# Two tables of a Fourier stage, kept outside the stage and loaded by the stage before it

## The chip, the cores and the metric

The kernel runs on one core of a Trainium2 chip. The metric is the device time of one execution in microseconds (us), as the median of the runs shown; lower is better. A core has TensorE (matrix products; PE in the profile, its weight loads PEld), VectorE (DVE), ScalarE (ACT), GpSimd (POOL) and SyncE (SP), which here only issues transfers. The engines run side by side and wait for one another by semaphores; transfers (DMA) are carried by sixteen DMA engines.

## The reference

A token mixer of three branches with gates, then a second block over 1040 tokens (16 prepended ones and 1024): a hybrid mixer and a mixture of 64 experts, all in 32-bit floats. The change lies in the hybrid mixer:

```
proj = hn @ w_in
f_in, qkv, z, ab, gate_f, gate_d = jnp.split(proj, points, axis=-1)
fg = f_in.reshape(bsz, seq_len, N_FGROUPS, FGROUP_DIM).astype(jnp.float32)
f_mix = jnp.real(jnp.fft.fft2(fg, axes=(1, 3), norm="ortho")).astype(h.dtype)
qkv = jax.nn.silu(depthwise_conv_centred(qkv, conv_w))
q, k, v = jnp.split(qkv, [QK_WIDTH, 2 * QK_WIDTH], axis=-1)
g_f = -jnp.exp(a_log_f.astype(jnp.float32)) * jax.nn.softplus(a_f + dt_bias_f.astype(jnp.float32))
```

`f_in` has four groups of 128 channels. Each is transformed over its 1040 tokens and its 128 channels. `q`, `k` and `v` of eight heads of 128 channels are convolved over the tokens with five taps, and `q` and `k` are normalised. `g_f` and `g_b` are decays of a recurrence that comes later.

## The kernel before

`build` calls the stages one after the other; at the end of each, `Stage.give_back` frees its semaphores and joins all engines in a barrier, so a stage's transfers and products start only when the one before has ended on every engine. In each stage every engine has a program of its own, written out by hand; its instructions run in that order, and an instruction that waits holds up all behind it on its engine.

A projection is spread over several stages: `Projection` keeps the normalised tokens in SBUF (`in2_h_hi_sb`, `in2_h_lo_sb`), and a `Stretch` of it gives a stage's engines tiles of 128 output columns to work on beside their own work. A tile's weights are loaded by SP (`load`, L252), split in a high and a low part by VectorE (`split`, L260 and L262), multiplied by TensorE (`product`, L272: 72 products a tile, of three kinds) and stored by ScalarE (`store`, L284). Two places for the weights are taken in turn.

**The heads' stage**, `heads_qkv` (tiles `qkv_`), runs over eight heads, two to a turn, with three tiles of the projection beside each head. SP loads two small constants (`ones`, `eps`, L1825 and L1826), then head by head `x` (L1833: 3 x 128 rows of 1040 tokens, 1.6 MB) and its taps (L1834), and the tiles' weights. TensorE begins with tile 0, whose weights are there and split already. VectorE convolves: `q` in five passes over `x` (L1864 and L1861), then the split of tile 1, then `k` in five passes, the split of tile 2, and `v`. TensorE takes tile 1 when it is split:

```
                        if q:
                            tiles.split(v, g, TPH * u + q)
                        if q == 0:
                            v.wait_ge(ld[u], g * 32 + 32)
```

**The Fourier stage**, `fourier_and_decays` (tiles `four_`), comes right behind. It needs two tables: `chan` (128 x 256, 0.13 MB: cosines and sines over the channels) and `fold` (87 partitions of 4 x 3 x 261 numbers, 12,528 bytes each: the cosines and sines over the tokens, folded to a quarter). For each of the four groups of channels `g`:

- SP loads the group (`load_group`, L2022, 0.53 MB into one of two places; groups 2 and 3 wait until the place was read).
- VectorE folds it (`fold_group`, L2148 to L2159).
- TensorE multiplies by `chan` (`channels`, L2061, 24 products), ScalarE copies the three results out (`take_channels`, L2101).
- TensorE multiplies by `fold` (`tokens`, L2075, 24 products in four sums), ScalarE copies the sine sums (`take_sines`, L2108), VectorE puts the output together (`take_tokens`, four additions, L2170 to L2174), ScalarE stores it.

TensorE's order is `channels(0)`, `channels(1)`, `tokens(0)`, `channels(2)`, `tokens(1)`, some transposes, `channels(3)`, `tokens(2)`, `tokens(3)`. Beside it VectorE and ScalarE compute the decays from nine small loads (`a`, `b`, `par`, `dirs`, `cmask`, `ident`, L2027 to L2033), and their order on VectorE is `fold_group(0)`, two steps of the decays, `fold_group(1)`, a wait for ScalarE's exponential and logarithm, eight more steps of the decays (L2184 to L2192), `take_tokens(0)`, `fold_group(2)`, `take_tokens(1)`, `fold_group(3)`, and what is left. ScalarE takes `take_channels(0)` ahead of that exponential. In the kernel before TensorE waits for `chan` at the start of its program and for `fold` at the start of `tokens(0)`:

```
            t.wait_ge(cst, 16)
...
                else:
                    t.wait_ge(fold_ld, 16)
```

Of the kernel before, what the change touches and what calls it, by code (L numbers as in the profile page):

```python
# [15 lines left out]
F32 = mybir.dt.float32  # L16
I32 = mybir.dt.int32
F32R = mybir.dt.float32r
# [5 lines left out]
P = 128  # L24
D = 1024
KT = D // P
# [4 lines left out]
LEN = SEQ + N_META  # L31
# [18 lines left out]
HEADS = 8  # L50
# [3 lines left out]
Z_AT = QKV_AT + 3 * HEADS * DK  # L54
AB_AT = Z_AT + HEADS * DK
GF_AT = AB_AT + 4 * HEADS
IN2 = GF_AT + 2 * D
ROWS = 104
# [3 lines left out]
FOLD = LEN // 4 + 1  # L62
FOLD_R = FOLD // 3
# [1719 lines left out]
                dve.wait_ge(lg_rdy, n_tiles)  # L1783


def heads_qkv(nc, p2T, taps_d, ones_d, eps_d, qT_d, kT_d, vT_d, tiles):


    with ExitStack() as ctx:
        st = Stage(nc, ctx, "qkv")  # L1790
# [6 lines left out]
        ones = st.sb("ones", [P, P])  # L1797
# [9 lines left out]

        bank = st.ps("bank", [P, 2, 512])
        cst = st.sem("consts_loaded")
        ld = st.sems("head_loaded", PER)  # L1810
        x_used = st.sem("x_used")
        zero = st.sem("padding_zeroed")
# [10 lines left out]
        @block.sync  # L1823
        def _(sp):
            sp.dma_start(ones[:, :], ones_d).then_inc(cst, 16)  # L1825
            sp.dma_start(eps[:, :], eps_d).then_inc(cst, 16)  # L1826
            with sp.Fori(0, HEADS // PER) as g:
                for u in range(PER):
                    if u:
                        tiles.load(sp, g, TPH * u)  # L1830

                    sp.wait_ge(x_used, PER * g + u + 1)
                    sp.dma_start(x[:, u, :, pad:pad + N], src[ds(g * (PER * P) + u * P, P), :, :]).then_inc(ld[u], 16)  # L1833
                    sp.dma_start(taps[:, u, :, :], tp[ds(g * (PER * P) + u * P, P), :, :]).then_inc(ld[u], 16)  # L1834
                    for n in range(1, TPH):
                        tiles.load(sp, g, TPH * u + n)
                tiles.load(sp, g, tiles.per)

        @block.vector
        def _(v):  # L1840
# [108 lines left out]
            tiles.end_store(a_)  # L1949


def fourier_and_decays(nc, p2T, chan_d, fold_d, yfT, alog_d, dtb_d, dirs_d, chunk_mask_d, ident_d, gc_d, tot_d, etot_d, sc_d):

# [1 line left out]
    with ExitStack() as ctx:  # L1957
        st = Stage(nc, ctx, "four")
        N, H, Q = LEN, LEN // 2, LEN // 4
        G = F_W // P  # L1960
        FC = FOLD // FOLD_R
        chan = st.sb("chan", [P, 2, P])
        fold = st.sb("fold", [FOLD_R, 4, FC, FOLD])
        f = st.sb("f", [P, 2, N])
        sums = st.sb("sums", [P, 2, 2, H + 1])
        x = st.sb("folded", [P, 2, 4, FOLD])
# [5 lines left out]
        dirs = st.sb("dirs", [HD, 2])  # L1972
        cmask = st.sb("cmask", [HD, N])
        ident = st.sb("ident", [P, P])
# [15 lines left out]
        bank = st.ps("bank", [P, 8, 512])  # L1990
        Z_B, Y_B, D_B = 0, 3, 7
        CE, CO, SE, SO = range(4)
        cst = st.sem("cosines_loaded")
        fold_ld = st.sem("folded_tables_loaded")
        f_ld = st.sems("group_loaded")
        summed = st.sem("group_summed")
        folded = st.sem("group_folded")
# [19 lines left out]
        @block.sync  # L2017
        def _(sp):
            def load_group(g):
                if g >= 2:  # L2020
                    sp.wait_ge(summed, 2 * (g - 1))
                sp.dma_start(f[:, g % 2, :], p2T[g * P:(g + 1) * P, :]).then_inc(f_ld[g % 2], 16)  # L2022

            load_group(0)
            sp.dma_start(chan[:, :, :], chan_d.rearrange("p (m c) -> p m c", m=2)).then_inc(cst, 16)
            for d in range(2):
                sp.dma_start(a[8 * d:8 * d + 8, :], rows[0, d]).then_inc(ld, 16)  # L2027
                sp.dma_start(b[8 * d:8 * d + 8, :], rows[1, d]).then_inc(ld, 16)
            sp.dma_start(par[:, 0:1], alog_d).then_inc(ld, 16)
            sp.dma_start(par[:, 1:2], dtb_d).then_inc(ld, 16)  # L2030
            sp.dma_start(dirs[:, :], dirs_d).then_inc(ld, 16)
            sp.dma_start(cmask[:, :], chunk_mask_d.broadcast_to([HD, N])).then_inc(ld, 16)
            sp.dma_start(ident[:, :], ident_d).then_inc(ld, 16)  # L2033
            load_group(1)
            sp.dma_start(fold[:, :, :, :], fold_d).then_inc(fold_ld, 16)
            load_group(2)
            load_group(3)
            sp.wait_ge(dv, 9)
            sp.dma_start(tot_d, tot[:, :]).then_inc(tt, 16)
            sp.dma_start(gc_d, gc[:, :]).then_inc(stored, 16)  # L2040
            sp.wait_ge(tt, 16)
            sp.dma_start(totb[:, :, :].rearrange("p h c -> p (h c)"),
                         tot_d.rearrange("(a h) c -> a (h c)", a=1).broadcast_to([P, HD * NCH])).then_inc(tb, 16)
            sp.wait_ge(ac, 7)
            sp.dma_start(etot_d.rearrange("(a h) c -> a (h c)", a=1), etot[0:1, :, :].rearrange("p h c -> p (h c)")).then_inc(stored, 16)
            sp.wait_ge(dv, 15)
            sp.dma_start(sc_d.rearrange("h t k -> t h k"), tok[:, :, :, :].rearrange("t h k c -> t h (k c)")).then_inc(stored, 16)
            sp.wait_ge(stored, 48)

        @block.tensor  # L2050
        def _(t):
            t.wait_ge(cst, 16)

            def channels(g):
                s = g % 2
                t.wait_ge(folded, g + 2)
                if g:
                    t.wait_ge(z_rdy, FC * g)
                for c in range(FC):
                    for k in range(4):  # L2060
                        last = t.matmul(bank[:FOLD_R, Z_B + c, k * P:(k + 1) * P], x[:, s, k, c * FOLD_R:(c + 1) * FOLD_R], chan[:, k // 2, :],  # L2061
                                        start=True, stop=True)
                    last.then_inc(z_done, 1)

            def tokens(g):
                s = g % 2
                t.wait_ge(z_rdy, FC * (g + 1))
                if g:
                    t.wait_ge(sines_rdy, 2 * g)
                    t.wait_ge(y_rdy, 4 * g)  # L2070
                else:
                    t.wait_ge(fold_ld, 16)
                for k in (SE, CE, SO, CO):
                    for c in range(FC):
                        last = t.matmul(bank[:, Y_B + k, 0:FOLD], z[:, s, k, c, :], fold[:, k, c, :], start=(c == 0), stop=(c == FC - 1))  # L2075
                    last.then_inc(y_done, 1)

            channels(0)
            for g in range(G):
                if g + 1 < G:  # L2080
                    channels(g + 1)
                tokens(g)
                if g == 1:
                    t.wait_ge(ld, 16 * 9)
                    for n, (src, q) in enumerate(((gc, (dv, 9)), (b, (ac, 1)))):
                        t.wait_ge(*q)
                        for c in range(NCH):
                            at = n * (NCH * HD) + c * HD
                            last = t.transpose(bank[:ROWS, D_B, at:at + HD], src[:, c * ROWS:(c + 1) * ROWS], ident[:HD, :HD])
                        last.then_inc(pe, 1)  # L2090
# [1417 lines left out]
def build(nc, t, c, out):  # L3508
# [16 lines left out]
    resid = scratch("resid", [LEN, D])  # L3525


    with ExitStack() as kept_ctx:
        kept = [kept_ctx.enter_context(nc.sbuf_tensor(f"in1_{n}_sb", [P, KT, SEQ], F32R)) for n in ("h_hi", "h_lo")]
        stream = Projection(nc, kept_ctx, "in1", kept, SEQ, t["w_in"][0], pT)  # L3530
# [21 lines left out]
    p2T = scratch("p2T", [IN2, LEN])  # L3552
    qT_d, kT_d, vT_d, ydT = (scratch(n, [HEADS * DK, LEN]) for n in ("qT", "kT", "vT", "ydT"))
    yfT = scratch("yfT", [F_W, LEN])
    gc_d = scratch("gc", [HD, LEN])
    tot_d = scratch("tot", [HD, NCH])
    etot_d = scratch("etot", [HD, NCH])
    sc_d = scratch("sc", [HD, ROWS, 6 * NCH])
    resid2 = scratch("resid2", [LEN, D])
    with ExitStack() as kept_ctx:  # L3560
        kept = [kept_ctx.enter_context(nc.sbuf_tensor(f"in2_{n}_sb", [P, KT, LEN], F32R)) for n in ("h_hi", "h_lo")]

        stream = Projection(nc, kept_ctx, "in2", kept, LEN, t["w_in_2"][0], p2T)
        head_turns = HEADS // 2
        norm_project(nc, "in2n", resid, LEN, ROWS, t["norm1_cols"], stream,
                     [(stream.stretch(1, (AB_AT, 1)), 4 * HEADS, 0), (stream.stretch(Z_AT // (2 * P), (0, 2)), P, None)], c["ident"], c["rms_cols"])
        heads_qkv(nc, p2T, t["conv2_taps_cols"], c["ones"], c["rms_cols"], qT_d, kT_d, vT_d,
                  stream.stretch(head_turns, (Z_AT, HEADS // head_turns), (GF_AT, 2 * KT // head_turns)))
    fourier_and_decays(nc, p2T, c["chan"], c["folded"], yfT, t["a_log_cols"], t["dt_bias_cols"], c["dirs"], c["chunk_mask2"], c["ident"],
                       gc_d, tot_d, etot_d, sc_d)  # L3570
    delta_scan(nc, p2T, qT_d, kT_d, vT_d, gc_d, etot_d, sc_d, c["dmask"], c["strict"], c["ident"], c["eye_blocks"],
               t["out_norm_cols"], ydT)
    hn_d = scratch("hn", [LEN, D])
# [29 lines left out]
```

## Time and profile before

| what | us |
|---|---|
| median of 3 runs | 3885.82 |
| lowest and highest of the runs | 3882.49, 3888.94 |
| the profiled execution, its own time | 3884.66 |
| its span, first to last instruction | 3882.8 |
| the heads' stage in it, first load to last product | 1793.6 to 2101.6 |
| the Fourier stage, first load to the next stage's first load | 2112.3 to 2185.7 |

A time in the profile is counted from the start of the span. Of an engine a row shows when an instruction started, how long it took, the line of the kernel, what it wrote and read, and in brackets how long the engine had been idle before it and what ended that. "PEclk", the granted clock, is a share of TensorE's full speed of 2.4 GHz: 1.00 or 0.50 (1.2 GHz), and what lies between is a mean over both. "DMA share" is the mean busy share of the sixteen DMA engines. A row of SP shows when a transfer was asked for, not when it came.

### The profile page before, as it was taken

Reading aid. Unit: us, or ns where it says so; the run is one execution under the profiler, and the core shown is the slowest. Engines: PE = TensorE matmul, PEld = TensorE weight load, DVE = VectorE, ACT = ScalarE, POOL = GpSimd, SP = SyncE. Lnnn points to the kernel's source line nnn. Section 1 sums busy time; section 2 is a strip of 40 time slices with the busy share of each in tenths; the row PEclk is TensorE's granted clock in tenths of the full one; section 3 lists DMA queues with packets and bytes.
Section 4 is the critical chain, followed back from the end, with each engine's and each line's share of the span. In section 5 each row is a group of like instructions: output and inputs, shape, how many; then the busy total and the mean of one; then the engine's idle time right before and its main releaser. Section 6 shows DMA issues by size and latency. Waiting matters only on the chain. (4 is left out here: it accounts for less than half of the span.)

```text
span 3882.8 us, 80291 instructions
## 1 busy us (share of the span) xinstructions
PE 3343.7 (86%) x33244; PEld 2798.3 (72%) x33244; DVE 1559.7 (40%) x2567; ACT 1024.9 (26%) x2001; POOL 382.6 (10%) x407
## 2 busy tenths in 40 slices
PE   7999999888879959999997599999977994988773
PEld 5877777788757749998996488888867873544441
DVE  3145653444336541113765345545444434111113
ACT  2122311122232120012454144445432110211112
POOL 0000000000000000000000132223110000222222
PEclk9999999999989979999998699999988996999997
DMA  3335455311245233233543311111006236999997
GB/s 109 97 113 190 160 204 182 98 51 45 79 173 185 92 95 92 88 94 121 180 158 135 100 33 40 40 51 40 25 12 223 77 97 259 417 419 418 413 414 299
DMA packets 314843, 594.14 MB, mean 153 GB/s; under 512 B 57249, under 2 KB 221962, under 8 KB 285590
## 3 DMA queue, kind: packets, MB, share of 16 engines
q1 hardware_dynamic: 263897, 456.63, 33.2%
q10 hardware_dynamic: 39780, 116.90, 8.5%
q0 software_dynamic: 10928, 17.08, 1.2%
q8 instruction: 193, 3.16, 0.3%
q14 instruction: 45, 0.37, 0.0%
HBM read 471.32 MB, written 139.97 MB: 157 GB/s over the span
## 5 line engine op out<-in xcount | busy, mean ns | idle before, releaser
L3204 PE MATMUL ex_bank_ps<-ex_w_gate_up_sb,ex_xT_sb 128*64 128x256 f32 x2240 | 284.5, 409 | 85.2 <-DMA ex_w_gate_up_sb<-in_w_up_e 77.4
L3204 PEld LDWEIGHTS ex_bank_ps<-ex_w_gate_up_sb,ex_xT_sb 128*64 128x64 f32 x2240 | 167.0, 142 | 214.8 <-issue 124.0
L260 DVE CAST in_w_hi_sb<-in_w_sb 128x1024 fp32r<-128x1024 f32 x119 | 82.0, 689 | 550.3 <-PE in2n_bank_ps L272 268.2
L272 PE MATMUL in2n_bank_ps<-in_h_hi_sb,in_w_hi_sb 128*128 128x352 f32 (+3 forms) x696 | 224.8, 323 | 3.8 <-DVE in_h_lo_sb L384 3.8
L272 PE MATMUL in2n_bank_ps<-in_h_lo_sb,in_w_hi_sb 128*128 128x352 f32 (+3 forms) x696 | 224.2, 322 | 0.0
L272 PE MATMUL in2n_bank_ps<-in_h_hi_sb,in_w_lo_sb 128*128 128x352 f32 (+3 forms) x696 | 223.8, 322 | 0.0
L1460 PE MATMUL mix_bank_ps<-mix_y_hi_sb,mix_wb_hi_sb 128*128 128x512 f32 (+2 forms) x480 | 170.5, 355 | 57.6 <-DVE mix_y_lo_sb L1691 44.6
L272 PE MATMUL qkv_tile_bank_ps<-in_h_hi_sb,in_w_hi_sb 128*128 128x352 f32 (+1 forms) x576 | 192.5, 334 | 8.3 <-DMA qkv_eps_sb<-const_rms_cols 7.5
L3395 DVE TENSOR_TENSOR ex_hidden_sb<-ex_silu_g_sb,ex_bank_ps 128x128 f32<-128x128 f32 x70 | 20.2, 288 | 442.5 <-ACT ex_silu_g_sb L3256 442.5
L272 PE MATMUL qkv_tile_bank_ps<-in_h_lo_sb,in_w_hi_sb 128*128 128x352 f32 (+1 forms) x576 | 185.4, 322 | 0.0
L272 PE MATMUL qkv_tile_bank_ps<-in_h_hi_sb,in_w_lo_sb 128*128 128x352 f32 (+1 forms) x576 | 185.2, 322 | 0.0
L1460 PE MATMUL mix_bank_ps<-mix_y_lo_sb,mix_wb_hi_sb 128*128 128x512 f32 (+2 forms) x480 | 169.1, 352 | 0.0
L1460 PE MATMUL mix_bank_ps<-mix_y_hi_sb,mix_wb_lo_sb 128*128 128x512 f32 (+2 forms) x480 | 168.8, 352 | 0.0
L272 PE MATMUL prep_tile_bank_ps<-in_h_hi_sb,in_w_hi_sb 128*128 128x512 f32 x384 | 153.9, 401 | 5.1 <-PEq L159 5.1
L272 PE MATMUL prep_tile_bank_ps<-in_h_lo_sb,in_w_hi_sb 128*128 128x512 f32 x384 | 150.3, 391 | 0.0
L272 PE MATMUL prep_tile_bank_ps<-in_h_hi_sb,in_w_lo_sb 128*128 128x512 f32 x384 | 150.2, 391 | 0.0
L262 DVE TENSOR_TENSOR in_w_lo_sb<-in_w_sb,in_w_hi_sb 128x1024 fp32r<-128x1024 f32 x119 | 145.1, 1219 | 4.1
L2543 PE MATMUL dlt_bank_ps<-dlt_powers_sb 64*64 64x64 f32 x2560 | 145.2, 219 | 0.5 <-issue 0.5
L2672 DVE TENSOR_TENSOR dlt_p_blocks_sb<-dlt_p_blocks_sb,dlt_bank_ps 128x256 f32<-128x256 f32 x200 | 83.8, 419 | 144.7 <-PE dlt_bank_ps L2527 144.4
L1460 PEld LDWEIGHTS mix_bank_ps<-mix_y_hi_sb,mix_wb_hi_sb 128*128 128x128 f32 x480 | 91.7, 191 | 69.1 <-issue 56.2
L2807 ACT ACTIVATE dlt_powers_sb<-dlt_bank_ps 128x512 f32<-128x512 f32 x160 | 95.8, 599 | 159.8 <-PE dlt_bank_ps L2543 158.1
L1621 POOL TENSOR_TENSOR mix_y_lo_sb<-mix_raw_sb,mix_y_hi_sb 128x1024 fp32r<-128x1024 f32 (+1 forms) x8 | 20.2, 2531 | 1157.0 <-ACT mix_y_hi_sb L1547 1157.0
(471 smaller groups left out, 8194.8 us busy)
## 6 DMA issues: line engine op xcount, KB each, us to landing
ex_w_gate_up_sb<-in_w_gate_e SPq DMA_DIRECT2D x70, 1024.0 KB, 21.1
ex_w_gate_up_sb<-in_w_up_e SPq DMA_DIRECT2D x70, 1024.0 KB, 30.0
ex_w_down_sb<-in_w_down_e SPq DMA_DIRECT2D x70, 1024.0 KB, 29.4
in_w_sb<-in_w_in SPq DMA_DIRECT2D x118, 512.0 KB
scr_pT<-in_o_sb ACTq DMA_DIRECT2D x65, 512.0 KB
scr_p2T<-in_o_sb ACTq DMA_DIRECT2D x52, 520.0 KB
qkv_x_sb<-scr_p2T SPq DMA_DIRECT2D x8, 1560.0 KB
mix_gate_sb<-scr_pT SPq DMA_DIRECT2D x24, 512.0 KB, 3.4
```

Source lines behind the costliest of these rows:

```text
L260: dve.tensor_copy(self.w_hi[:, s, :, 0:width], w).then_inc(self.w_hi_rdy, 1)
L262: dve.tensor_tensor(self.w_lo[:, s, :, 0:width], w, self.w_hi[:, s, :, 0:width].bitcast(F32), ALU.subtract).then_inc(self.w_split, 1)
L272: last = pe.matmul(self.psum(s, n)[:width, 0:m], w_[:, s, k, 0:width], h_[:, k, a:a + m], start=(k == 0 and z == 0), stop=(k == KT - 1 and ...
L1460: last = pe.matmul(bank[:, 4 * s + c, 0:w], w_[:, s, k, :], y_[:, k0[n] + k, a:a + w], start=(k == 0 and z == 0), stop=(k == kts[n] - 1 an ...
L1621: pool.tensor_tensor(y_lo[:, j, :], raw[:, j % RAW, :], y_hi[:, j, :].bitcast(F32), ALU.subtract).then_inc(y_split_pool, 1)
L2543: last = t.matmul(bank[p, b, at:at + CA], n(r - 1, m, p), nt(r - 1, m, p), start=True, stop=True)
L2672: vb.step(v.tensor_tensor(pc[:, m, :], pc[:, m, :], blocks(p_bank(("P", r, u)), 4), ALU.add), "P", r, u)
L2807: ins = a_.activation(nn[:, r % 2, m, :, :].rearrange("p m x w -> p (m x w)"), bank[:, b, :], ACT.Copy)
L3204: last = t.matmul(bank[m * BT:(m + 1) * BT, GU_B + b % 2, 0:2 * P], xT[:, s, k, at:at + BT], wgu[:, ws, :, k, m::M], start=(k == 0), stop= ...
L3395: v.tensor_tensor(h[:, s, :], sg[:, s, :], bank[:, GU_B + s, P:2 * P], ALU.mult).then_inc(h_rdy, 1)
```

## The change

The two tables are allocated in `build` around both stages, outside `kept`. `heads_qkv` gets them as a list and SP asks for them after its two constants and ahead of head 0's `x`; at the end of its program it waits for both. `fourier_and_decays` gets the two tables themselves, loses their loads and TensorE's two waits for them, and asks for group 1 right after group 0 instead of after the nine small loads. Shapes and contents of all transfers stay. The tables take 13.5 KB of each partition during the normalisation and the heads' stage.

```
 def heads_qkv(nc, p2T, taps_d, ones_d, eps_d, qT_d, kT_d, vT_d, tiles, tables):
...
+        tab_ld = st.sem("tables_loaded")
...
             sp.dma_start(ones[:, :], ones_d).then_inc(cst, 16)
             sp.dma_start(eps[:, :], eps_d).then_inc(cst, 16)
+            for dst, table in tables:
+                sp.dma_start(dst, table).then_inc(tab_ld, 16)
             with sp.Fori(0, HEADS // PER) as g:
...
+            sp.wait_ge(tab_ld, 16 * len(tables))
...
 def fourier_and_decays(...):
-        chan = st.sb("chan", [P, 2, P])
-        fold = st.sb("fold", [FOLD_R, 4, FC, FOLD])
...
             load_group(0)
-            sp.dma_start(chan[:, :, :], chan_d.rearrange("p (m c) -> p m c", m=2)).then_inc(cst, 16)
+            load_group(1)
             for d in range(2):
...
             sp.dma_start(ident[:, :], ident_d).then_inc(ld, 16)
-            load_group(1)
-            sp.dma_start(fold[:, :, :, :], fold_d).then_inc(fold_ld, 16)
             load_group(2)
...
-            t.wait_ge(cst, 16)
...
-                else:
-                    t.wait_ge(fold_ld, 16)
...
+    with ExitStack() as tables_ctx:
+        fold = tables_ctx.enter_context(nc.sbuf_tensor("four_fold_sb", [FOLD_R, 4, FOLD // FOLD_R, FOLD], F32))
+        chan = tables_ctx.enter_context(nc.sbuf_tensor("four_chan_sb", [P, 2, P], F32))
...
+                      [(chan[:, :, :], c["chan"].rearrange("p (m c) -> p m c", m=2)), (fold[:, :, :, :], c["folded"])])
+        fourier_and_decays(nc, p2T, chan, fold, yfT, ...)
```

SP at the head of the heads' stage, in the kernel before (a row is a line of the kernel, an instruction and what it moves; ISA rows make addresses for the transfer behind them, `in_w_sb` are the tiles' weights):

```order
L1825 DMA qkv_ones_sb<-const_ones 128x128
L1826 DMA qkv_eps_sb<-const_rms_cols 128x2
L1827 UNCONDITIONAL_BRANCH
L1827 ISA
L1833 ISA
L1833 DMA qkv_x_sb<-scr_p2T 128x3x1040
L1834 ISA
L1834 DMA qkv_taps_sb<-in_conv_taps_cols 128x3x5
```

The same place in the changed kernel:

```order
L1826 DMA qkv_ones_sb<-const_ones 128x128
L1827 DMA qkv_eps_sb<-const_rms_cols 128x2
L1830 DMA four_chan_sb<-const_chan 128x256
L1830 DMA four_fold_sb<-const_folded 87x3132
L1831 UNCONDITIONAL_BRANCH
L1831 ISA
L1837 ISA
L1837 DMA qkv_x_sb<-scr_p2T 128x3x1040
L1838 ISA
L1838 DMA qkv_taps_sb<-in_conv_taps_cols 128x3x5
```

Both tables now stand ahead of `x` and the taps on SP's queue.

SP in the Fourier stage, in the kernel before, from the transfer that follows group 0's (`four_f_sb` are the groups):

```order
L2025 DMA four_chan_sb<-const_chan 128x256
L2027 DMA four_a_sb<-scr_p2T 8x1040
L2028 DMA four_b_sb<-scr_p2T 8x1040
L2027 DMA four_a_sb<-scr_p2T 8x1040
L2028 DMA four_b_sb<-scr_p2T 8x1040
L2029 DMA four_par_sb<-in_a_log_cols 16x1
L2030 DMA four_par_sb<-in_dt_bias_cols 16x1
L2031 DMA four_dirs_sb<-const_dirs 16x2
L2032 DMA four_cmask_sb<-const_chunk_mask 16x1040
L2033 DMA four_ident_sb<-const_ident 128x128
L2022 DMA four_f_sb<-scr_p2T 128x1040
L2035 DMA four_fold_sb<-const_folded 87x3132
```

In the changed kernel, from group 0's transfer on:

```order
L2023 DMA four_f_sb<-scr_p2T 128x1040 x2
L2028 DMA four_a_sb<-scr_p2T 8x1040
L2029 DMA four_b_sb<-scr_p2T 8x1040
L2028 DMA four_a_sb<-scr_p2T 8x1040
L2029 DMA four_b_sb<-scr_p2T 8x1040
L2030 DMA four_par_sb<-in_a_log_cols 16x1
L2031 DMA four_par_sb<-in_dt_bias_cols 16x1
L2032 DMA four_dirs_sb<-const_dirs 16x2
L2033 DMA four_cmask_sb<-const_chunk_mask 16x1040
L2034 DMA four_ident_sb<-const_ident 128x128
L2023 DMA four_f_sb<-scr_p2T 128x1040 x2
```

Group 1 took the place of `chan`, and behind `ident` groups 2 and 3 follow without the table between.

## Rows read from the trace of the kernel before

**Rows 1.** The page: busy time, share of the span and instructions of an engine.

```profile
PE 3343.7 (86%) x33244; PEld 2798.3 (72%) x33244; DVE 1559.7 (40%) x2567; ACT 1024.9 (26%) x2001; POOL 382.6 (10%) x407
```

**Rows 2.** Waits of TensorE, Fourier stage: total us, times, longest.

```profile
PE four_bank_ps L2061 <- DVE four_folded_sb L2159: 24.1, 3, 17.7
PE four_bank_ps L2075 <- DMA four_fold_sb<-const_folded: 8.9, 1, 8.9
```

**Rows 3.** Timeline, Fourier stage: start, us, engine, line, out<-in, [idle before <-releaser].

```profile
2119.27 4.96 PE L2061 MATMUL four_bank_ps<-four_chan_sb,four_folded_sb 128*87 128x128 f32 x24 [17.70 <-DVE four_folded_sb L2159]
...
2124.26 0.59 ACT L2101 ACTIVATE four_z_sb<-four_bank_ps 87x512 f32<-87x512 f32 x1 [0.68 <-PE four_bank_ps L2061]
...
2125.00 2.83 PE L2061 MATMUL four_bank_ps<-four_chan_sb,four_folded_sb 128*87 128x128 f32 x24 [0.77 <-ACT four_z_sb L2101]
...
2128.22 1.23 DVE L2184 SCALAR_TENSOR_TENSOR four_x_sb<-four_x_sb,four_ab_sb 16x1040 f32<-16x1040 f32 x1 [3.66 <-ACT four_ab_sb L2120]
...
2136.13 1.29 DVE L2192 SCALAR_TENSOR_TENSOR four_gc_sb<-four_suf_sb,four_dirs_sb,four_gc_sb 16x1040 f32<-16x1040 f32 x1
...
2136.71 10.78 PE L2075 MATMUL four_bank_ps<-four_fold_sb,four_z_sb 87*128 87x261 f32 x24 [8.89 <-DMA four_fold_sb<-const_folded]
...
2142.36 0.43 DVE L2170 TENSOR_TENSOR four_yf_sb<-four_sines_sb,four_bank_ps 128x261 f32<-128x261 f32 x1 [4.95 <-PE four_bank_ps L2075]
...
2147.53 0.42 DVE L2173 TENSOR_TENSOR four_yf_sb<-four_sines_sb,four_bank_ps 128x260 f32<-128x260 f32 x1 [4.40 <-PE four_bank_ps L2075]
...
2148.21 0.69 DVE L2148 TENSOR_TENSOR four_sums_sb<-four_f_sb 128x519 f32<-128x519 f32 x1
...
2151.24 4.36 PE L2061 MATMUL four_bank_ps<-four_chan_sb,four_folded_sb 128*87 128x128 f32 x24 [3.75 <-DVE four_folded_sb L2159]
...
2155.44 5.46 PE L2075 MATMUL four_bank_ps<-four_fold_sb,four_z_sb 87*128 87x261 f32 x24
```

**Rows 4.** Timeline, SP in the Fourier stage: the requests of group 1 and the table.

```profile
2116.77 0.44 SPq L2022 DMA_DIRECT2D four_f_sb<-scr_p2T  x1
...
2117.25 0.31 SPq L2035 DMA_DIRECT2D four_fold_sb<-const_folded  x1
```

**Rows 5.** Windows, while the table comes: engines' busy us, PEclk, DMA share, GB/s.

```profile
2128.00:2130.00 2.00, 0.00 (x0) 0.00 (x0) 1.74 (x2) 1.75 (x4) 0.00 (x0) 1.00 0.18 75
2132.00:2134.00 2.00, 0.00 (x0) 0.00 (x0) 1.93 (x3) 0.00 (x0) 0.00 (x0) 0.50 0.18 75
```

**Rows 6.** One tile, `four_f_sb`, from 2122 to 2124: group 3's request and landing.

```profile
L2022 SPq DMA_DIRECT2D four_f_sb<-scr_p2T x1: 327/327/327, 2123.0 to 2123.0; - x1
...
DMA to landing us min/median/max: 16.1/16.1/16.1
```

**Rows 7.** Timeline, start of the heads' stage.

```profile
1793.98 0.42 SPq L1826 DMA_DIRECT2D qkv_eps_sb<-const_rms_cols  x1
1794.77 0.39 SPq L1833 DMA_DIRECT2D qkv_x_sb<-scr_p2T  x1
...
1801.97 0.76 DVE L1864 TENSOR_SCALAR qkv_y_sb<-qkv_x_sb,qkv_taps_sb 128x1040 f32<-128x1040 f32 x1 [8.04 <-DMA qkv_taps_sb<-in_conv_taps_cols]
...
1808.73 1.22 DVE L262 TENSOR_TENSOR in_w_lo_sb<-in_w_sb,in_w_hi_sb 128x1024 fp32r<-128x1024 f32 x1
...
1810.08 0.42 PE L272 MATMUL qkv_tile_bank_ps<-in_h_hi_sb,in_w_hi_sb 128*128 128x352 f32 x1 [0.80 <-DVE in_w_lo_sb L262]
```

**Rows 8.** Windows, heads' stage: PE, PEld, DVE, ACT, POOL, PEclk, DMA share, GB/s.

```profile
1796.10:1809.30 13.20, 13.18 (x72) 12.90 (x72) 7.15 (x7) 1.11 (x1) 0.00 (x0) 0.88 0.66 199
...
1798.00:1800.00 2.00, 2.00 (x10) 2.00 (x10) 0.00 (x0) 0.00 (x0) 0.00 (x0) 0.65 1.02 418
...
1810.10:1821.56 11.46, 11.46 (x72) 11.46 (x73) 11.18 (x11) 4.73 (x7) 0.00 (x0) 1.00 0.87 275
...
2060.00:2101.60 41.60, 41.57 (x253) 40.07 (x251) 26.34 (x24) 21.66 (x30) 0.00 (x0) 1.00 0.24 89
```

**Rows 9.** One tile, `qkv_ones_sb`: from request to landing.

```profile
DMA to landing us min/median/max: 1.9/1.9/1.9
```

More of the change, by code:

```diff
@@ L1783, in _ @@
                 dve.wait_ge(lg_rdy, n_tiles)
-def heads_qkv(nc, p2T, taps_d, ones_d, eps_d, qT_d, kT_d, vT_d, tiles):
+def heads_qkv(nc, p2T, taps_d, ones_d, eps_d, qT_d, kT_d, vT_d, tiles, tables):
     with ExitStack() as ctx:
@@ L1809, in heads_qkv @@
         cst = st.sem("consts_loaded")
+        tab_ld = st.sem("tables_loaded")
         ld = st.sems("head_loaded", PER)
@@ L1826, in _ @@
             sp.dma_start(eps[:, :], eps_d).then_inc(cst, 16)
+            for dst, table in tables:
+                sp.dma_start(dst, table).then_inc(tab_ld, 16)
             with sp.Fori(0, HEADS // PER) as g:
@@ L1837, in _ @@
                 tiles.load(sp, g, tiles.per)
+            sp.wait_ge(tab_ld, 16 * len(tables))
         @block.vector
@@ L1949, in _, with fourier_and_decays @@
             tiles.end_store(a_)
-def fourier_and_decays(nc, p2T, chan_d, fold_d, yfT, alog_d, dtb_d, dirs_d, chunk_mask_d, ident_d, gc_d, tot_d, etot_d, sc_d):
+def fourier_and_decays(nc, p2T, chan, fold, yfT, alog_d, dtb_d, dirs_d, chunk_mask_d, ident_d, gc_d, tot_d, etot_d, sc_d):
     with ExitStack() as ctx:
@@ L1961, in fourier_and_decays @@
         FC = FOLD // FOLD_R
-        chan = st.sb("chan", [P, 2, P])
-        fold = st.sb("fold", [FOLD_R, 4, FC, FOLD])
         f = st.sb("f", [P, 2, N])
@@ L1992, in fourier_and_decays @@
         CE, CO, SE, SO = range(4)
-        cst = st.sem("cosines_loaded")
-        fold_ld = st.sem("folded_tables_loaded")
         f_ld = st.sems("group_loaded")
@@ L2024, in _ @@
             load_group(0)
-            sp.dma_start(chan[:, :, :], chan_d.rearrange("p (m c) -> p m c", m=2)).then_inc(cst, 16)
+            load_group(1)
             for d in range(2):
@@ L2033, in _ @@
             sp.dma_start(ident[:, :], ident_d).then_inc(ld, 16)
-            load_group(1)
-            sp.dma_start(fold[:, :, :, :], fold_d).then_inc(fold_ld, 16)
             load_group(2)
@@ L2051, in _ @@
         def _(t):
-            t.wait_ge(cst, 16)
             def channels(g):
@@ L2070, in tokens @@
                     t.wait_ge(y_rdy, 4 * g)
-                else:
-                    t.wait_ge(fold_ld, 16)
                 for k in (SE, CE, SO, CO):
@@ L3559, in build @@
     resid2 = scratch("resid2", [LEN, D])
[L3560 to L3570, printed above, removed]
+    with ExitStack() as tables_ctx:
+        fold = tables_ctx.enter_context(nc.sbuf_tensor("four_fold_sb", [FOLD_R, 4, FOLD // FOLD_R, FOLD], F32))
+        chan = tables_ctx.enter_context(nc.sbuf_tensor("four_chan_sb", [P, 2, P], F32))
+        with ExitStack() as kept_ctx:
+            kept = [kept_ctx.enter_context(nc.sbuf_tensor(f"in2_{n}_sb", [P, KT, LEN], F32R)) for n in ("h_hi", "h_lo")]
+            stream = Projection(nc, kept_ctx, "in2", kept, LEN, t["w_in_2"][0], p2T)
+            head_turns = HEADS // 2
+            norm_project(nc, "in2n", resid, LEN, ROWS, t["norm1_cols"], stream,
+                         [(stream.stretch(1, (AB_AT, 1)), 4 * HEADS, 0), (stream.stretch(Z_AT // (2 * P), (0, 2)), P, None)], c["ident"], c["rms_cols"])
+            heads_qkv(nc, p2T, t["conv2_taps_cols"], c["ones"], c["rms_cols"], qT_d, kT_d, vT_d,
+                      stream.stretch(head_turns, (Z_AT, HEADS // head_turns), (GF_AT, 2 * KT // head_turns)),
+                      [(chan[:, :, :], c["chan"].rearrange("p (m c) -> p m c", m=2)), (fold[:, :, :, :], c["folded"])])
+        fourier_and_decays(nc, p2T, chan, fold, yfT, t["a_log_cols"], t["dt_bias_cols"], c["dirs"], c["chunk_mask2"], c["ident"],
+                           gc_d, tot_d, etot_d, sc_d)
     delta_scan(nc, p2T, qT_d, kT_d, vT_d, gc_d, etot_d, sc_d, c["dmask"], c["strict"], c["ident"], c["eye_blocks"],
```

## The prediction, made before the changed kernel was run

> **What bounds the kernel now.** The page comes first: TensorE is busy for 86% of the span [rows 1], so a change counts only where it moves a time at which TensorE, or the engine that TensorE waits for, goes on. The change touches two stages, and each was read for the wait that ends last in it.
>
> In the Fourier stage the waits of TensorE are few [rows 2]: it waits 24.1 us for the folding on VectorE and once, for 8.9 us, for the table `fold`. The timeline shows where that wait lies [rows 3]. TensorE ends `channels(1)` at 2125.00 + 2.83 = 2127.83 and starts `tokens(0)` at 2136.71, when the table has come. VectorE is on the decays until 2136.13 + 1.29 = 2137.42, then waits for `tokens(0)`: `take_tokens(0)` starts at 2142.36, its second half at 2147.53, `fold_group(2)` at 2148.21. TensorE can take `channels(2)` only at 2151.24, released by that folding. From there to the end of the stage the work is one chain. So the table holds the stage back, but VectorE is a second bound close behind it.
>
> How the table travels shows in the DMA columns. It is asked for at 2117.25 and lands at 2136.7, 19.4 us for 87 x 12,528 bytes = 1.09 MB [rows 3, 4]. While it alone is under way, the DMA engines are 0.18 busy and move 75 GB/s [rows 5]: 0.18 x 16 = 2.9, so about three of the sixteen carry it. And group 3, asked for at 2123.0, lands 16.1 us later, at 2139.1, which is 2.4 us after the table [rows 6], though thirteen engines stood idle: the part of a group that falls to those three engines stays behind the table.
>
> In the heads' stage the start counts [rows 7]. VectorE waits 8.04 us for head 0's `x` and taps and starts the convolution at 1801.97; after its first five passes it splits the weights of tile 1, done at 1809.95, and TensorE, which has finished tile 0, waits 0.80 us for that until 1810.08. Afterwards TensorE has no gap: 41.57 of 41.60 us busy in the last stretch, after 11.46 of 11.46 in tile 1 [rows 8].
>
> **The change, part by part.**
>
> *Table out of the Fourier stage.* `tokens(0)` can start right after `channels(1)`, at 2127.9, while the clock is at its upper level (1.00 from 2128 to 2130 [rows 5]); at that level the same 24 products take 5.46 us, at the lower 10.78 [rows 3]. They end at 2133.3, or at 2138.6 if the clock were low. VectorE comes free at 2137.42. `take_tokens(0)` then takes twice the 0.68 from 2147.53 to 2148.21 [rows 3], so `fold_group(2)` starts at 2138.8 instead of 2148.21: **-9.4 us**. With a low clock it starts 0.72 after 2138.6, -8.9. The rest of the chain comes along; whether the clock rises at the same places in it may shift it by 1 us either way, so the ends are -8 and -10.5. What is late next is VectorE's decays; they wait for ScalarE (3.66 us [rows 3]), whose exponential stands behind `channels(0)`, and nothing of that moves.
>
> *`chan` out.* TensorE's first wait of the stage is for the folding, 17.7 us [rows 2], not for `chan`: 0.
>
> *Group 1 asked for first.* No wait for group 1 stands in the waits of before, so nothing is won. The nine small loads now stand behind 0.53 MB where 0.13 MB stood. The rate of 418 GB/s [rows 8] makes that 1 us, and ScalarE's third copy of `channels(0)` waits 0.68 us for TensorE anyway [rows 3]: taken as 0, at most +0.3.
>
> *Tables into the heads' stage.* SP now issues `chan` and `fold` ahead of head 0's `x`. Two issues at the pitch of 0.4 us put `fold` at about 1794.8 and `x` at 1795.6 (it is at 1794.77 now [rows 7]). That alone would be 0.8 us. But `x` needs every DMA engine (1.02 busy from 1798 to 1800 [rows 8]), and three of them now hold the table. Its landing, bounded from below: 1.09 MB at 75 GB/s is 14.5 us, and 1.9 us pass even for a small load [rows 9], so 1794.8 + 16.4 = 1811.2. From above: 19.4 us as it took, 1814.2. I take 17.4, the nearer to the lower, because the 19.4 hold some queueing behind group 1, issued 0.48 us ahead [rows 4]: 1812.2. Behind it `x`: the rest of two groups (1.06 MB) took 2.4 us after the table [rows 6], `x` holds 1.60 MB, so 3.6 us; the taps I put at 0.3 (0 to 1). VectorE starts at 1816.1 instead of 1801.97: **+14.1 us** (12.8 to 16.8). Tile 1's split, and TensorE's wait for it, move with that: the wait of 0.8 becomes 14.9.
>
> *TensorE's restart.* After such a gap the clock is at its lower level: from 1796.10, after a pause, the 72 products of tile 0 took 13.18 us where tile 1's 72 took 11.46 [rows 8]. Tile 1 now pays that difference: **+1.7 us**, up to twice as much if the clock rises later. TensorE has no gap in what follows [rows 8] in which it could make good, so all of this stays.
>
> *The rest* (one semaphore fewer, SP's wait at the end for tables that landed 290 us before): 0.
>
> Sum: -9.4 + 14.1 + 1.7 = **+6.4 us**. The profiled execution of before took 3884.66 us, so it would be 3891.1; the median of the runs, 3885.82, lies 1.2 us higher, and on it the forecast is **3892.2 us**.
>
> **A rule beside the row.** The rows say about three engines at 75 GB/s. The Trainium skill, page DMA: Bandwidth & Descriptors, section Why a DMA increments its semaphore by 16 and not by 1, says that a transfer uses the largest number up to 16 that divides its slowest dimension; 87 rows give 3, and with that page's 27 GiB/s an engine the table would take an estimated 12.5 us instead of 14.5. By that estimate the sum would be +4.4.
>
> **The rivals.** About 0.2% of the time, 7.8 us, is what a measurement of this kernel can tell from no change.
>
> *The table is slower here (slower than before).* In the heads' stage the three engines move the table while the other thirteen move `x` and then two weight tiles, and rows of before show no table beside so much traffic. If it needs the full 19.4 us, and the taps and the clock their upper ends, the sum is -9.4 + 16.8 + 3.4 = +10.8: 3896.6 us. It decides from a delay of `x` of 15.5 us on (15.5 + 1.7 - 9.4 = 7.8), a landing of the table at about 1813.6. For it: the 19.4 us are the only landing of this table that there is. Against: the 0.5 us behind group 1, and the clock's rise about 3 us after the start from 1796.10 (0.65 from 1798 to 1800 [rows 8]).
>
> *`x` passes the table, or the delay is made good (faster).* If the three engines served `x` beside the table, only 0.8 us of issue would be left, taken up by no slack: -8.6; if later heads took up the delay, -9.4. Some 3876.8 us. Against the first stands group 3's 16.1 us [rows 6], against the second a TensorE without gaps [rows 8].
>
> *The tables cost their bytes only (no change that can be told).* 1.22 MB at 418 GB/s [rows 8] are 2.9 us, with the issues 3.7; with a restart of 1.7 the sum is -4.0: 3881.8 us. Against it stand the 75 GB/s [rows 5]. The same page of the Trainium skill, section Anatomy of one DMA, has a rule that gives this: a fixed 2.0 us plus the bytes at 436 GB/s, an estimated 4.5 us for `fold`; the 19.4 us of the trace disagree.
>
> **How the numbers follow.** Forecast with a sum between 0 and 7.8: 0.55. Table slower, over 7.8: 0.35, because the forecast lies only 1.4 below that mark and its terms reach further up than down. `x` passes, or is made good: 0.05. Bytes only: 0.05. So faster 0.05, same 0.60 (0.55 + 0.05), slower 0.35. For the range: the ends of the terms are 12.8 + 1.7 - 10.5 = +4.0 and 16.8 + 3.4 - 8 = +12.2, that is 3889.8 to 3898.0; the runs scatter by 3.3 us below the median, which takes the low end to 3886.5. At the upper end all terms would have to be at their worst together, so nothing is added: 3886.5 to 3898.
>
> **What would show it.** Right: in the heads' stage VectorE's first convolution starts after a wait of some 22 us (now 8.04), TensorE waits about 15 us for tile 1's split, at the lower clock; in the Fourier stage no wait for `fold` is left, `tokens(0)` follows `channels(1)` at once in about 5.5 us, and `channels(2)` starts 9 us earlier counted from the stage's first load. Wrong: a convolution that starts less than 5 us later than before; gaps in TensorE's later tiles that shrink; or a VectorE that still waits for `tokens(0)` after the decays.

## The result and the profile after

The changed kernel takes 3898.9 us (median of 8 runs, 3892.98 to 3903.17), the kernel before in the same comparison 3887.04 (8 runs): ratio 1.0029, 95% interval 1.002 to 1.0039. The change makes the kernel slower by about 11 us, 0.3%. The forecast of 3892.2 had the mechanism and the direction of its sum, but called the step too small to be told; 3898.9 lies 0.9 us above its range.

In the profiled execution of the changed kernel (span 3895.2 us against 3882.8) the heads' stage lasts from 1793.32 to 2130.14 where the Fourier stage asks for its first group, 336.8 us against 318.7 before (1793.57 to 2112.31): **+18.1**. The Fourier stage lasts to 2194.65, 64.5 us against 73.4: **-8.9**. The two stages make +9.2 us of it.

The start of the heads' stage, timeline of the changed kernel (columns as in rows 3):

```profile
1794.67 0.31 SPq L1830 DMA_DIRECT2D four_fold_sb<-const_folded  x1
1795.35 0.40 SPq L1837 DMA_DIRECT2D qkv_x_sb<-scr_p2T  x1
...
1818.31 0.76 DVE L1869 TENSOR_SCALAR qkv_y_sb<-qkv_x_sb,qkv_taps_sb 128x1040 f32<-128x1040 f32 x1 [24.62 <-DMA qkv_taps_sb<-in_conv_taps_cols]
...
1826.41 0.66 PE L272 MATMUL qkv_tile_bank_ps<-in_h_hi_sb,in_w_hi_sb 128*128 128x352 f32 x1 [17.53 <-DVE in_w_lo_sb L262]
```

Read against [rows 7]: `x` is asked for 0.8 us later than before, counted from the stage's first load (2.03 us against 1.20), but VectorE waits 24.62 us for it instead of 8.04, and TensorE waits 17.53 us for tile 1's weights instead of 0.80. The windows of the same stretch show who kept `x` (columns as in rows 8):

```profile
1798.00:1800.00 2.00, 2.00 (x11) 2.00 (x11) 0.00 (x0) 0.00 (x0) 0.00 (x0) 0.80 0.99 346
...
1806.00:1808.00 2.00, 2.00 (x15) 2.00 (x14) 0.00 (x0) 0.00 (x0) 0.00 (x0) 1.00 0.19 78
...
1812.00:1814.00 2.00, 0.00 (x0) 0.00 (x0) 0.00 (x0) 0.00 (x0) 0.00 (x0) 0.62 0.18 75
...
1826.41:1839.40 12.99, 12.99 (x73) 12.99 (x74) 12.67 (x12) 4.74 (x7) 0.00 (x0) 0.88 0.79 247
```

At first all engines are busy (0.99). From 1806 to 1814 only about three are (0.19, 78 GB/s), with the signature of [rows 5]. That it is `fold`, and that the rest of `x` stands behind it, shows in the DMA packets of the changed kernel, here those from 1804 to 1811 and those from 1811 to 1818.4. In these stretches the packets above 8 KB are rows of `fold` (12,528 bytes) and those between 2 and 8 KB rows of `x` (4160 bytes).

```profile
DMA packets 274, 0.63 MB, mean 90 GB/s; under 512 B 37, under 2 KB 232, under 8 KB 232
DMA packets 1272, 0.94 MB, mean 127 GB/s; under 512 B 96, under 2 KB 1194, under 8 KB 1266
```

Up to 1804, 312 of the 384 rows of `x` have been sent. Then, to 1811, come 42 rows of the table (274 - 232) and none of `x` (232 - 232); after 1811 the table's last 6 rows (1272 - 1266) and the 72 left of `x` (1266 - 1194). These 72 are three sixteenths of 384, the part of three engines. The last of the three signals of the table's landing is at 1814.11 in the trace's semaphore events. Meanwhile TensorE has nothing to do, and its granted clock falls (0.62 from 1812 to 1814, a mean over both levels); tile 1, from 1826.41 to 1839.35, takes 12.9 us at a mean of 0.88 where [rows 8] have 11.46 at 1.00.

The Fourier stage, timeline of the changed kernel:

```profile
2143.46 4.52 PE L2058 MATMUL four_bank_ps<-four_chan_sb,four_folded_sb 128*87 128x128 f32 x24 [2.26 <-DVE four_folded_sb L2154]
...
2147.82 5.46 PE L2070 MATMUL four_bank_ps<-four_fold_sb,four_z_sb 87*128 87x261 f32 x24
...
2153.81 1.29 DVE L2187 SCALAR_TENSOR_TENSOR four_gc_sb<-four_suf_sb,four_dirs_sb,four_gc_sb 16x1040 f32<-16x1040 f32 x1
...
2155.14 0.43 DVE L2165 TENSOR_TENSOR four_yf_sb<-four_sines_sb,four_bank_ps 128x261 f32<-128x261 f32 x1
...
2156.49 0.69 DVE L2143 TENSOR_TENSOR four_sums_sb<-four_f_sb 128x519 f32<-128x519 f32 x1
...
2159.52 5.04 PE L2058 MATMUL four_bank_ps<-four_chan_sb,four_folded_sb 128*87 128x128 f32 x24 [6.24 <-DVE four_folded_sb L2154]
```

`tokens(0)` (L2070) follows `channels(1)` without a wait and at the upper clock, 5.46 us instead of 10.78 [rows 3]. VectorE goes from the decays straight into `take_tokens(0)` (2155.14) and then into `fold_group(2)` (2156.49). `channels(2)` starts 29.4 us after the stage's first request (2130.14), 38.9 before (2151.24 - 2112.31).

### The profile page after: what moved, and what is told of

The parts are those of the page before. It is cut to its first block and busy times, and to the rows that moved or that the text cites. A ratio compares the mean times of both kernels' runs of the same rounds, so it can differ in the third digit from the quotient of the medians.

```text
span 3895.2 us, 80290 instructions
## 1 busy us (share of the span) xinstructions
PE 3341.9 (86%) x33244; PEld 2799.9 (72%) x33244; DVE 1559.5 (40%) x2567; ACT 1024.9 (26%) x2001; POOL 383.1 (10%) x407
```

## The experiments

My theory was the one of the forecast: `fold`, 87 rows, travels on about three DMA engines, and what of `x` falls to these stays behind it. The rivals: the place of the tables in SBUF, the bytes themselves, and the order within one queue.

**Tables asked for late.** The tables stay outside, but SP asks for them behind the last weights:

```
-            for dst, table in tables:
-                sp.dma_start(dst, table).then_inc(tab_ld, 16)
             with sp.Fori(0, HEADS // PER) as g:
...
+            for dst, table in tables:
+                sp.dma_start(dst, table).then_inc(tab_ld, 16)
             sp.wait_ge(tab_ld, 16 * len(tables))
```

> Tables stay outside the stage, but SP asks for them at the end of its program in the heads' stage, behind the last weights. Theory (three engines hold the table and head 0's x stays behind it): the heads' stage takes 318.7 us again (first load to the Fourier stage's first load; 336.8 with the change), VectorE's first convolution starts about 8.4 us after the first load, the Fourier stage keeps its 64.5 us (73.4 before), in all about 3878 us, 9 less than before. Rival (it is not the queue but where the tables lie in SBUF, or that they are kept through the stage): the heads' stage stays at 335 to 337 us, in all about 3896 us.

Measured: 3883.51 us against 3887.02 for the kernel before, ratio 0.9983 (0.9974 to 0.9992). The heads' stage takes 318.6 us (1792.63 to 2111.18), the first convolution starts 8.2 us after its first load, and the Fourier stage takes 63.75 us (to 2174.93). Timeline and windows of this kernel:

```profile
1800.86 0.76 DVE L1869 TENSOR_SCALAR qkv_y_sb<-qkv_x_sb,qkv_taps_sb 128x1040 f32<-128x1040 f32 x1 [7.87 <-DMA qkv_taps_sb<-in_conv_taps_cols]
...
2073.39 0.30 SPq L1841 DMA_DIRECT2D four_fold_sb<-const_folded  x1
```

```profile
2078.00:2082.00 4.00, 4.00 (x27) 4.00 (x26) 3.93 (x5) 2.15 (x2) 0.00 (x0) 1.00 0.18 76
```

The same table moves at the same 76 GB/s, under a TensorE that is busy all the time. The place in SBUF is out; all that the heads' stage lost came from the table's place in the order of requests. This version beats both kernels. The gain of 3.5 us on the medians (6.6 by the ratio) is less than the Fourier stage alone shows (9.6), and less than the 9 expected.

**The table cut into 80 and 7 rows**, at the same early place:

```
-                      [..., (fold[:, :, :, :], c["folded"])])
+                      [..., (fold[0:80, :, :, :], c["folded"][0:80]), (fold[80:FOLD_R, :, :, :], c["folded"][80:FOLD_R])])
```

> The changed kernel, but fold is asked for in two transfers of 80 and 7 partitions, at the same place ahead of head 0's x. Theory: 80 rows spread over all sixteen engines, so x is late by the tables' bytes alone: first convolution 3 to 5 us later than before (16.6 us with the change), TensorE's wait for tile 1 is 4 to 6 us, heads' stage 322 to 326 us, Fourier 64.5 us, in all 3880 to 3885 us. Rival (the extra 1.2 MB ahead of x cost what they cost, however they are cut): heads' stage 336 us, in all 3896 us.

Measured: 3885.96 us, ratio 0.9999 (0.9989 to 1.0008). The heads' stage takes 326.0 us (1792.60 to 2118.59), the Fourier stage 64.9. The wait of VectorE for `x` and a window of this kernel:

```profile
1806.34 0.76 DVE L1869 TENSOR_SCALAR qkv_y_sb<-qkv_x_sb,qkv_taps_sb 128x1040 f32<-128x1040 f32 x1 [13.38 <-DMA qkv_taps_sb<-in_conv_taps_cols]
```

```profile
1796.00:1798.00 2.00, 2.00 (x9) 2.00 (x8) 0.00 (x0) 0.00 (x0) 0.00 (x0) 0.50 1.04 276
```

With the same bytes at the same place, all engines are busy (1.04) and the wait is 13.38 instead of 24.62 us; the number of rows in one transfer is what made the difference. `x` is still 5.3 us later than before, a little more than the 3 to 5 expected (the table came at 276 GB/s in this window, not at the 418 of `x`), and TensorE's wait for tile 1 is 6.3 us where 4 to 6 were expected. The heads' stage is 7.3 us longer than before, and that eats most of the Fourier stage's gain.

**Only the cut, nothing moved**, in the kernel before:

```
-            sp.dma_start(fold[:, :, :, :], fold_d).then_inc(fold_ld, 16)
+            for q in (slice(0, 80), slice(80, FOLD_R)):
+                sp.dma_start(fold[q, :, :, :], fold_d[q]).then_inc(fold_ld, 16)
...
-                    t.wait_ge(fold_ld, 16)
+                    t.wait_ge(fold_ld, 32)
```

> The kernel before, with nothing moved: only fold's load in the Fourier stage is cut into 80 and 7 partitions. Theory: fold lands 6 to 8 us after it is asked for (19.4 before), tokens(0) follows channels(1) without a wait, the Fourier stage takes 64 to 65 us (73.4 before), the heads' stage stays at 318.7, in all about 3878 us. Rival (the stage is only faster when the table is there ahead of it): tokens(0) still waits 5 us or more for fold, Fourier stage 69 us or more, 3883 us or more.

Measured: 3881.06 us against 3887.02, ratio 0.9981 (0.9972 to 0.999). The heads' stage takes 318.6 us, the Fourier stage 65.7 (2113.03 to 2178.69). Timeline of this kernel:

```profile
2117.96 0.80 SPq L2036 DMA_DIRECT2D four_fold_sb<-const_folded  x2
...
2128.32 5.46 PE L2076 MATMUL four_bank_ps<-four_fold_sb,four_z_sb 87*128 87x261 f32 x24
```

`tokens(0)` starts 10.4 us after the request and waits for nothing. The table's last landing signal is at 2126.92 in the semaphore events, 9.0 us after the request where 6 to 8 were expected, and the stage and the whole are 1 and 3 us longer than expected. Still, two lines in the stage itself bring nearly all that moving the table was to bring, and cost the heads' stage nothing. Its interval overlaps that of the late tables; which of the two is the faster is not told.

**The table asked for by ScalarE**, on another queue, at the start of its program:

```
             a_.sem_inc(stored, 48)
+            dst, table = tables[1]
+            a_.dma_start(dst, table).then_inc(tab_ld, 16)
             a_.wait_ge(cst, 32)
```

> The changed kernel, but ScalarE asks for fold (in one transfer of 87 rows) at the start of its program in the heads' stage, on its own queue; SP asks for chan as in the change. Theory (order within one queue is what holds x): the three engines alternate between the two queues, x loses half its rate on them: first convolution 3 to 8 us later than before, heads' stage 323 to 330 us, in all 3881 to 3888 us. Rival (a DMA engine finishes one transfer's rows before another's, whatever the queue): first convolution 15 us or more later, heads' stage 335 us or more, in all 3895 us.

Measured: 3899.02 us, ratio 1.0027 (1.0018 to 1.0036); heads' stage 337.0 us, the first convolution 24.8 us after the first load, as in the change (25.0). These are the times of the rival. Rows of this kernel, the timeline and the answer on the tile `qkv_eps_sb`:

```profile
1807.20 0.66 PE L272 MATMUL qkv_tile_bank_ps<-in_h_hi_sb,in_w_hi_sb 128*128 128x352 f32 x1 [18.54 <-DMA qkv_eps_sb<-const_rms_cols]
...
1818.46 0.76 DVE L1869 TENSOR_SCALAR qkv_y_sb<-qkv_x_sb,qkv_taps_sb 128x1040 f32<-128x1040 f32 x1 [24.43 <-DMA qkv_taps_sb<-in_conv_taps_cols]
```

```profile
DMA to landing us min/median/max: 12.8/12.8/12.8
```

Even `eps`, 1 KB asked for 0.3 us after the table on the other queue, landed only after 12.8 us (1.8 in the kernel before), and TensorE's first product waited for it. But the rival's mechanism, one transfer's rows to the end before another's, is not what the packets show. From 1807 to 1810.45 (queue, packets, MB, share of 16 engines; q10 is ScalarE's queue, q1 SP's):

```profile
q10 hardware_dynamic: 18, 0.23, 16.6%
q1 hardware_dynamic: 18, 0.02, 1.6%
```

The 18 on q10 are rows of `fold` of 12,528 bytes, the 18 on q1 rows of `chan` of 1024 bytes: the queues take turns row by row, whatever the rows' size. It was so for `eps` before. Its last 24 rows of 8 bytes (three sixteenths of 128) came between 1799.0 and 1805.9, next to 29 rows of the table, after 18 rows of the table had gone ahead. Then came `chan`, and the first of the last 72 rows of `x` only at 1810.96. So my theory had the turns right and their price wrong: I had given `x` half of the three engines, but `eps` and `chan` stand ahead of it on SP's queue, and each of their small rows waited for one big row of the table. Another queue was no way around the table.

**Group 1 first, alone**, in the kernel before:

```
             load_group(0)
+            load_group(1)
...
-            load_group(1)
             sp.dma_start(fold[:, :, :, :], fold_d).then_inc(fold_ld, 16)
```

> The kernel before, with one thing of the change alone: group 1 is asked for right after group 0, ahead of chan and the small loads; both tables stay in the Fourier stage. Theory (group 1 was never waited for): Fourier stage 72 to 74 us (73.4 before), tokens(0) still waits for fold, in all within 2 us of before. Rival (part of the Fourier stage's 8.9 us comes from group 1): Fourier stage 70 us or less.

Measured: 3885.06 us against 3886.56, ratio 0.9995 (0.9986 to 1.0005); Fourier stage 73.2 us. Group 1 brings nothing; the 8.9 us are the table's. Here the table was asked for at 2115.77, 4.5 us after group 1, and TensorE's wait for it (5.3 us) ended at 2135.08: 19.3 us again.

**The table alone on its way**, to measure it: SP waits for both tables before it asks for `x`.

```
                 sp.dma_start(dst, table).then_inc(tab_ld, 16)
+            sp.wait_ge(tab_ld, 16 * len(tables))
             with sp.Fori(0, HEADS // PER) as g:
```

> The changed kernel, but SP waits until both tables have landed before it asks for head 0's x, so that fold travels with nothing beside it. It measures the table's own time. Theory (beside x and the weights the three engines are slowed; alone fold needs 14.5 us at 75 GB/s and about 2 us until its landing is told): SP's wait ends 16 to 17 us after fold is asked for, and x is asked for at about 1811. Rival (the table is as slow alone, 19 us as in the Fourier stage before): SP's wait ends 19 us or more after the request.

Measured, in a single run: 3895.72 us. SP's own waits and timeline in this kernel:

```profile
SPq L1832 <- DMA four_fold_sb<-const_folded: 16.8, 1, 16.8
```

```profile
1795.12 0.31 SPq L1830 DMA_DIRECT2D four_fold_sb<-const_folded  x1
```

The wait of 16.8 us begins behind the request (1795.12 + 0.31), so the table landed 17.1 us after it, a little over the 16 to 17 expected and well under 19; `x` is asked for at 1812.58. Alone the table is 2 us faster than beside the groups; and waiting for it before asking for `x` costs the heads' stage only 1.3 us more than asking at once (338.1 us against 336.8).

**The kernel before twice more**, for the stages behind the change. In the changed kernel's profile the delta stage is 4.3 us longer than in that of before, and I asked whether that is the change's.

> The kernel before, unchanged, for a second profile of it. It asks whether the 4.3 us by which the delta stage, two stages behind the change, is longer in the changed kernel's profile (733.8 against 729.5 us from its first load to its last instruction) come from the change. Theory (they do not; that stage varies from execution to execution): this profile shows 731 us or more, or the three profiles of before differ by 3 us or more. Rival (the change lengthens it): 729 to 730 us in each profile of before.

> The kernel before, unchanged, for a third profile, with the same question: 731 us or more in the delta stage, or 3 us between profiles, if it varies by itself; 729 to 730 us if the change lengthens it.

Measured (3888.33 and 3887.54 us): from its first load to its last instruction the delta stage takes 730.5 and 735.8 us, after 729.5 in the first profile and 733.8 in the change. Three profiles of one kernel differ by 6 us there; the 4.3 need no cause in the change. That scatter may also be why gains of 7 to 9 us in the two stages come out less sharply in the medians; no run shows it. In the same three profiles the heads' stage takes 318.5 to 318.9 us and the Fourier stage 73.4, 75.5 and 73.7, so the latter's gain is known to about 2 us only.

## Why the prediction was wrong, point by point

- *Table out of the Fourier stage, -9.4.* Right: the stage lost 8.9 us, `tokens(0)` came at the upper clock, VectorE's decays became the bound, `fold_group(2)` comes 0.03 + 1.35 us after them as worked out (2155.10 to 2156.49). About 0.7 us went in `channels(2)`, 5.04 us instead of 4.36, at a mean clock of 0.55 instead of 0.64.
- *`chan` out and group 1 first, 0.* Right for group 1, by the fifth experiment. `chan` out was not tried by itself; TensorE's first wait of the stage is for the folding after the change too (17.27 us, 17.70 before).
- *`x` stays behind the table.* Right, by the 72 rows of `x` above and by the first two experiments: late request, no delay; 80 rows, a third of it.
- ***The table's landing, 17.4 us: the step that failed.*** It took 19.4 us in the heads' stage, from the request at 1794.67 to the last landing signal at 1814.11, and VectorE started 4.2 us later, at 1818.31, where I had put 3.9 for `x` and the taps. I had taken the lower part of 16.4 to 19.4, because I put the long 19.4 of the Fourier stage down to queueing behind group 1. The runs show otherwise: with group 1 out of the way it is 19.3, alone 17.1. The packets tell the two places apart. In the Fourier stage before, 2.2 us pass from the request to the table's first row (2.0 with group 1 out of the way) and 16.6 from there to the end of its last row; in the changed heads' stage 1.15 and 17.8; alone there 1.15 and 15.4. So what I called queueing is about 1 us and not group 1's, and what lengthens the table here is the traffic under way beside it, `x` and two weight tiles. From 1797 to 1806 a row of the table took 0.62 us on average, and 0.47 afterwards, when the other engines stood idle; alone it took 0.51 in the same stretch behind the request. Why a row is slower then, no run shows. So the delay was 16.6 us, not 14.1 (the first convolution 25.0 us after the first load instead of 8.4). That is the rival "the table is slower here", for the reason given there, and beyond the 15.5 us that I gave as its point of decision.
- *The restart, +1.7.* Right: 12.9 us for tile 1 against 11.46, +1.5.
- *All of it stays.* Right: +16.6 and +1.5 make the +18.1 of the stage.
- *The sum.* -8.9 + 18.1 = +9.2 instead of +6.4; the medians say +11.9 and the interval 7.8 to 15.2. The range ended at 3898.0, because I added nothing for scatter at its upper end, and had no term for the delta stage, whose own scatter of 6 us I had not looked for. 3898.9 lies only 0.9 us above that end, and the kernel before came out 1.2 us higher here than in the three runs that I had built on; the real miss is the step itself, +11.9 us where I had +6.4 and called it too small to be told.
- *The rule on the number of engines* (the Trainium skill, DMA: Bandwidth & Descriptors, section Why a DMA increments its semaphore by 16 and not by 1) is borne out by the cut: 80 rows and 7 in place of 87 made all engines busy. The estimate of 12.5 us from that page's rate, which is for the bytes alone, was too short: alone the rows took 15.4 us from the first to the end of the last. The rule of 2.0 us plus the bytes at 436 GB/s, which the prediction sets against the 19.4 us, stands on that page, section Anatomy of one DMA, for transfers that GpSimd issues; SP issues these, so the 19.4 us do not test it.

## What to carry to other kernels

A transfer's place in the order of requests has a price where few engines carry it: before moving a load ahead of another stage's first one, look in the windows at how many DMA engines carry it, and put it behind the last thing that somebody waits for. If a table is late because its row count spreads badly, cut it into a well-divisible part and a rest; here that gave the gain without any move. And when an unknown time is bounded by a quiet and a loaded case, take the loaded one if the new place is loaded too.

## What the runs showed of the hardware that was not expected

A transfer on three engines holds up not only its own queue: 1 KB asked for on SP's queue 0.3 us after ScalarE asked for the table took 12.8 us instead of 1.8. The Trainium skill (DMA: Bandwidth & Descriptors, section Queues, rings and completion order) says that an engine takes turns between queues, a packet of many descriptors at a time. The trace agrees on the turns and not on the many: after 18 rows of the table, about six an engine, rows of the two queues came one for one (18 and 18 from 1807 to 1810.45). So each small row of `eps` paid for a big row of the table here. And the same table took 17.1 us alone and 19.3 to 19.4 beside traffic that for the most part travels on other engines.
